# A two-layer hybrid decoder step: scan rows broadcast by TensorE, a three-slot ring up to the experts, and a few smaller moves

## The chip, the cores and the metric

The kernel runs on one core of one Trainium2 chip. The metric is the device time of one execution in microseconds. All arithmetic is fp32. Engines: TensorE (PE, with its weight loads PEld), VectorE (DVE), ScalarE (ACT), GpSimd (POOL) and SyncE (SP), whose queue issues most transfers.

## The reference

One inference step of two layers over 320 tokens: a prompt of 256 and 8 sample sequences of 8 tokens. The model width is 1024.

```python
for i in range(DEPTH):                       # DEPTH = 2
    x = x + mixer(rmsnorm(x))                # SSD scan (16 heads) and retention (4 heads), then w_out
    x = x + cross_attend(rmsnorm(x))         # 4 heads, 256 memory tokens; samples have their own cached K/V
    x = x + hier_moe(rmsnorm(x))             # 16 experts, two per token
return rmsnorm(x)
```

What matters of the scan, for a chunk of tokens:

```python
a_cum = cumsum(dt * A)                                   # one value per head and token
Lmat = exp(where(causal, a_cum[l] - a_cum[s], -inf))     # per head: 128 x 128
y_diag = einsum('gls,ghls,sghp->lghp', CB, Lmat, xdt)
```

The kernel also returns the new states of both kinds, the convolution tails and the memory keys and values of the prompt.

## The kernel before

**Layout.** Activations lie feature-major: x and h are 128 partitions x 8 blocks x 320 tokens. A projection of 128 output features is `products`: eight matmuls (128x128 weights, 320 columns) into one PSUM bank. The profile counts two instructions for each fp32 matmul.

**The weight stream.** All weights, cached keys and values and sample states come from DRAM in one stream of "quads" of 2 MB, 84 per layer, in the order of use: 0 to 11 the input projections, 12 to 19 memory projections and states in turn, 20 to 23 the output projection (`Q_OUT`), 24 and 27 attention's queries, 25, 26, 28, 29 cached keys, 30 to 33 cached values, 34 and 35 attention's output projection, 36 to 83 the experts (`Q_MOE`), six per pair. SyncE's queue issues them strictly in that order, each after its slot is freed. Quads below 20 rotate over the 3 slots of `ring`; from 20 to 35 the kernel uses 4 slots, the fourth being `states_out`, which is free only when the state stores have landed (`s_store`), so quad 21 waits for them; the experts use 6, the last two in `work`. A freed slot is told by the first matmul behind the quad's last use (`free`, `first`).

**A layer on TensorE.** Eight value projections, of which the first runs before the sums of squares (`sums_of_squares`) of the norm; keys, queries, convolution input, gate z; transposes; then the scan. It has ten steps (`place_of`): four of prompt chunk 0, four of chunk 1, one for each half of the samples. A step handles 512 (head, token) pairs: 4 heads x 128 tokens, or 16 x 32. Between the steps' own matmuls TensorE does one projection of the gate g (steps 0 to 7) or of the memory keys (8 and 9). After the scan come retention, the sample states (the "state stage" below), output projection, attention and experts.

**A scan step.** VectorE's `differences(step)` needs the row `a_cum[h, l]` of its 512 pairs on all 128 partitions (`bc`) and subtracts the column value; ScalarE takes the exp (L1387, for chunk 1 also of `bc` itself, L1386); VectorE multiplies by the masked scores (L1795) and, for chunk 1, by C (L1801), which signals `s_lm`; TensorE then runs the step's matmuls (L764, L767), which signal `s_y`. The differences of step k+1 come ahead of the product of step k. The row gets onto all partitions so: GpSimd's queue writes `acum_row` to the DRAM tensor `flat`, and then for each step reads one row of 512 back with a partition step of zero (L2182), into one of two buffers; for steps from 2 on it first waits for `s_exp` of the step two back.

**Norm at a layer's start.** ScalarE squares x into h, VectorE adds the eight blocks into rstd (L1615, signal `s_acc0`), and one matmul with ones sums over partitions (L544). For the final norm eight accumulating matmuls (L548) do both.

**The start and the end.** The queue loads x, parameters and the first constants, then quad 0 in four pieces of 512 KB with own signals, so that each of the first projections waits for its piece alone. At the end it stores y in four pieces as the normed blocks come.

## Time and profile before

| what | us |
|---|---|
| median of 3 runs (1604.76 to 1609.58) | 1605.87 |
| the profiled execution | 1604.76 |
| its span, first to last instruction | 1603.0 |
| TensorE matmul busy in it | 1535.9 |
| mean granted TensorE clock (1 is full, 2.4 GHz) | 0.989 |

The profiled execution is one of the three. The span leaves out what lies around the program, 1.8 us here. A busy TensorE row has a modelled end, so start-to-start times say more than the mean of one instruction.

### The profile page before, as it was taken

What the parts mean: (1) busy time and instruction counts of PE and PEld (TensorE: products, weight loads), DVE (VectorE), ACT (ScalarE), POOL (GpSimd) and SP (SyncE); (2) the same over time, 40 slices, a digit from 0 to 9 for tenths busy, and PEclk for the clock granted to TensorE, in tenths of its full rate; (3) what the DMA queues carried; (4) which work ended last, traced back from release to release, by engine and by line L of the source; (5) the groups of instructions that cost most, each with busy time, mean ns of one, the idle gap of its engine ahead of it and who ended that gap; (6) DMA issues with size and microseconds to landing.
All of it is one profiled execution on the core that took longest, in us unless ns stands there. A gap on an engine that the chain in (4) does not pass through costs nothing.

```text
span 1603.0 us, 20261 instructions
## 1 busy us (share of the span) xinstructions
PE 1535.9 (96%) x8652; PEld 979.8 (61%) x8652; DVE 539.6 (34%) x1110; ACT 292.4 (18%) x614; POOL 28.0 (2%) x56
## 2 busy tenths in 40 slices
PE   7999999899999999999999998998999999999997
PEld 5776668577766554445367776685776675444543
DVE  3304654561132411211323065636412423121122
ACT  2013322140121301001100142212311212000102
POOL 0000000000000000000000000000000000000000
PEclk9999999999999999999999999998999999999999
DMA  7233322884267599999723242329733757999991
GB/s 312 105 117 146 136 93 101 320 326 173 105 244 302 234 414 404 404 402 410 283 80 131 105 159 97 132 106 358 298 139 135 303 212 315 403 404 409 408 395 60
DMA packets 31262, 387.77 MB, mean 242 GB/s; under 512 B 3776, under 2 KB 4224, under 8 KB 6592
## 3 DMA queue, kind: packets, MB, share of 16 engines
q1 hardware_dynamic: 26048, 357.74, 56.8%
q0 software_dynamic: 5120, 28.69, 4.5%
q8 instruction: 70, 1.15, 0.3%
q14 instruction: 24, 0.20, 0.0%
HBM read 361.66 MB, written 24.75 MB: 241 GB/s over the span
## 4 chain that ended last, share of the span: by engine, by line
PE 92%; DVE 3%; DMA 2%; ACT 1%; DVEq 1%; issue 1%; ACTq 0%; SPq 0%
PE psum L563 38%; PE psum L1139 14%; PE psum L917 9%; PE psum L1159 7%; PE psum L1184 5%; PE psum L1114 4%; DMA ring<-stream 2%; PE psum L579 1%; PE psum L570 1%; PE psum L1125 1%; PE psum L951 1%; PE psum L996 1%; PE psum L1014 1%; PE psum L967 1%; PE psum L764 1%; PE psum L576 1%
## 5 line engine op out<-in xcount | busy, mean ns | idle before, releaser
L563 PE MATMUL psum<-h,ring 128*128 128x320 f32 x1664 | 458.9, 436 | 0.9 <-issue 0.9
L563 PEld LDWEIGHTS psum<-h,ring 128*128 128x128 f32 x1664 | 315.8, 191 | 135.7 <-issue 9.2
L1139 PE MATMUL psum<-ring,work 128*64 128x512 f32 x768 | 170.3, 592 | 1.4 <-ACT work L1529 1.4
L563 PE MATMUL psum<-mem,ring 128*128 128x256 f32 x512 | 120.6, 391 | 7.2 <-DMA ring<-stream 7.2
L1139 PEld LDWEIGHTS psum<-ring,work 128*64 128x64 f32 x768 | 55.0, 137 | 110.2 <-issue 108.5
L563 PEld LDWEIGHTS psum<-mem,ring 128*128 128x128 f32 x512 | 97.8, 195 | 28.2 <-DMA ring<-stream 8.3
L1159 PE MATMUL psum<-work 128*64 128x512 f32 x512 | 113.4, 595 | 0.7 <-ACT work L1540 0.7
L917 PE MATMUL psum<-work,ring 128*128 128x320 f32 x384 | 104.9, 433 | 0.9 <-ACT work L1306 0.9
L917 PEld LDWEIGHTS psum<-work,ring 128*128 128x128 f32 x384 | 72.3, 190 | 30.9 <-ACT work L1306 1.8
L563 PE MATMUL psum<-work,ring 128*128 128x320 f32 x256 | 71.9, 443 | 11.7 <-DMA ring<-stream 10.5
L2062 DVE TENSOR_TENSOR x<-x,psum 128x320 f32<-128x320 f32 x128 | 62.5, 488 | 54.9 <-PE psum L1184 49.2
L1159 PEld LDWEIGHTS psum<-work 128*64 128x64 f32 x512 | 35.3, 137 | 67.5 <-issue 66.3
L1594 DVE TENSOR_TENSOR x<-x,psum 128x320 f32<-128x320 f32 x32 | 15.6, 488 | 175.7 <-PE psum L917 123.6
L1184 PE MATMUL psum<-work 128*128 128x320 f32 x256 | 73.2, 439 | 0.5 <-issue 0.5
L563 PEld LDWEIGHTS psum<-work,ring 128*128 128x128 f32 x256 | 49.8, 195 | 33.0 <-issue 13.7
L2107 DVE TENSOR_TENSOR work<-work,psum 128x512 f32<-128x512 f32 x16 | 11.0, 688 | 173.4 <-ACT work L1538 173.4
L1114 PEld LDWEIGHTS psum<-work 128*128 128x128 f32 x512 | 60.0, 196 | 13.7 <-issue 13.7
L1184 PEld LDWEIGHTS psum<-work 128*128 128x128 f32 x256 | 47.2, 190 | 31.5 <-issue 13.6
L1114 PE MATMUL psum<-work 128*128 128x128 f32 x512 | 63.0, 283 | 2.2 <-DVE work L2053 2.2
L1538 ACT ACTIVATE work<-psum 128x512 f32<-128x512 f32 x16 | 9.6, 597 | 285.6 <-PE psum L1139 285.6
L1139 PE MATMUL psum<-states_out,work 128*64 128x512 f32 x256 | 58.4, 598 | 0.0
L1326 ACT ACTIVATE work<-psum 128x256 f32<-128x256 f32 x24 | 9.2, 385 | 216.8 <-PE psum L563 216.8
(296 smaller groups left out, 1387.6 us busy)
## 6 DMA issues: line engine op xcount, KB each, us to landing
ring<-stream SPq DMA_DIRECT2D x111, 2048.0 KB, 11.0
work<-stream SPq DMA_DIRECT2D x32, 2048.0 KB, 9.9
states_out<-stream SPq DMA_DIRECT2D x24, 2048.0 KB, 9.6
st_out<-states_out POOLq DMA_DIRECT2D x12, 1024.0 KB, 11.4
st_out<-work POOLq DMA_DIRECT2D x6, 1024.0 KB, 7.5
work<-acum_flat POOLq DMA_DIRECT2D x10, 256.0 KB, 3.9
k_mem<-acum_flat POOLq DMA_DIRECT2D x10, 256.0 KB, 3.5
ring<-stream SPq DMA_DIRECT2D x4, 512.0 KB, 9.2
```

Source lines behind the costliest of these rows:

```text
L563: mm = pe.matmul(out, w[:, a:a + P], rhs[:, j, :], start=(j == 0), stop=(j == KD - 1))
L570: mm = pe.transpose(o, i, ident[0:i.shape[0], 0:i.shape[0]])
L576: return pe.transpose(out, src[:, cols(t)], ident)
L579: mm = pe.matmul(out[32 * j:32 * j + DS, :], src[:, own:own + DS], ident, start=True, stop=True, skip_group_check=True)
L764: mm = pe.matmul(o, x_of[t][:, hd * HD:(hd + 1) * HD], dec[:, 0, hh * n:(hh + 1) * n], start=True, stop=(t != 1), skip_group_check=True)
L917: mm = pe.matmul(psum[:, j % 4, 0:T], w[:, a:a + P], src, start=(i == 0), stop=(i == 15))
L951: mm = pe.matmul(psum[:, t, rr * M:(rr + 1) * M], q_all[:, k, tok(t)], k_mem[:, k, :], start=(c == 0), stop=(c == 1))
L1114: mm = pe.matmul(psum[:, 4 + half, i * P:(i + 1) * P], h_tok[:, t, j * P:(j + 1) * P], chosen[:, p, t, :], start=(i + t == 0), stop=False, ...
L1139: mm = pe.matmul(psum[ab * CAP:(ab + 1) * CAP, up, :], h_packed[:, p % 2, k, ab * CAP:(ab + 1) * CAP], w[:, a:a + BANK], start=(k == 0), s ...
L1159: mm = pe.matmul(psum[ab * CAP:(ab + 1) * CAP, 2 + half, :], hidden_t[:, f, ab * CAP:(ab + 1) * CAP], w[:, a:a + BANK], start=(f == 0), st ...
L1184: pe.matmul(psum[:, SPREAD[j % 4], 0:T], y_pair[:, j * P:(j + 1) * P], picked_t, start=True, stop=True).then_inc(s_spread, 1)
L2062: dve.tensor_tensor(x[:, j, :], x[:, j, :], psum[:, SPREAD[j % 4], 0:T], ALU.add)\
```

## The change

Five things:

1. The scan's rows no longer go through DRAM. VectorE builds, for each step, a block of 16 partitions x 512 that is zero outside the row of the right head (`head_rows_of`: `acum_row` times the identity, both repeated), in one buffer; TensorE multiplies ones (16 rows x 128 columns) with it and so has the row on all partitions of PSUM bank 5 or 7 (`broadcast`). Two of these stand ahead of the loop, the others two steps ahead inside it, behind the step's projection. VectorE and ScalarE read PSUM.
2. Quads 20 to 35 rotate over the 3 ring slots as those before do; the experts use the six slots in the order 0 to 5. The wait for the state stores moves from quad 21 to quad 39.
3. Quad 0 comes as one transfer, and the first constants go ahead of x.
4. The sums of squares at a layer's start are eight accumulating matmuls; VectorE's adds are gone.
5. y is stored in two halves from GpSimd's queue.

```diff
 def slot_of(q):
-    if q < Q_OUT:
-        return q % RING
-    return (2, 3, 0, 1)[(q - Q_OUT) % 4] if q < Q_MOE else (2, 3, 0, 1, 4, 5)[(q - Q_MOE) % WIDER]
+    return q % RING if q < Q_MOE else (q - Q_MOE) % WIDER
...
+            sp.dma_start(cst[:, 0:FIRST], consts[:, 0:FIRST]).then_inc(s_const, 16)
             sp.dma_start(x[:], x_in).then_inc(s_const, 16)
             sp.dma_start(par[:], params.rearrange("l p n -> p l n")).then_inc(s_const, 16)
-            sp.dma_start(cst[:, 0:FIRST], consts[:, 0:FIRST]).then_inc(s_const, 16)
...
-                    if q == SLOTS.index(3):
+                    if q == Q_MOE + RING:
                         for i in range(3):
                             sp.wait_ge(s_store[i], 16 * STORES[i] * (L + 1))
-                    if q == SLOTS.index(4):
+                    if q == Q_MOE + RING + 1:
                         sp.wait_ge(s_ottout, (L + 1) * 4)
                         sp.wait_ge(s_mvstore, 16 * (L + 1))
-                    if L + q == 0:
-                        for i in range(3):
-                            sp.dma_start(slots[s][:, i * SLAB:(i + 1) * SLAB], stream[q][:, i * SLAB:(i + 1) * SLAB])\
-                                .then_inc(s_slab[i], 16)
-                        sp.dma_start(slots[s][:, 3 * SLAB:], stream[q][:, 3 * SLAB:]).then_inc(loaded[s], 16)
-                    else:
-                        sp.dma_start(slots[s], stream[L * QUADS + q]).then_inc(loaded[s], 16)
+                    sp.dma_start(slots[s], stream[L * QUADS + q]).then_inc(loaded[s], 16)
...
-            for i in range(4):
-                c = slice(i * KD // 4, (i + 1) * KD // 4)
-                sp.wait_ge(s_h, DEPTH * KD + (i + 1) * KD // 4)
-                sp.dma_start(y_out[:, c, :], h[:, c, :]).then_inc(s_ystore, 16)
-            sp.wait_ge(s_ystore, 64)
...
-                if k == 0 and L < DEPTH:
-                    pe.wait_ge(s_acc0, L + 1)
-                    mm = pe.matmul(psum[:, sum_bank(L, k), 0:T], ones, rstd[:], start=True, stop=True)
-                elif k == 0:
+                if k == 0:
...
+                def broadcast(step):
+                    if step in (0, 4, 8):
+                        scores_cb(step // 4)
+                    pe.wait_ge(s_rows, L * 10 + step + 1)
+                    if step >= 2:
+                        pe.wait_ge(s_exp, L * 10 + step - 1)
+                    pe.matmul(psum[:, (5, 7)[step % 2], 0:BANK], ones[0:H, :], rows[0:H, :], start=True, stop=True)\
+                        .then_inc(s_bc, 1)
...
-                scores_cb(0)
+                broadcast(0)
+                broadcast(1)
...
-                    if step in (2, 6):
-                        scores_cb((step + 2) // 4)
+                    if step + 2 < 10:
+                        broadcast(step + 2)
...
-                        act.activation(dec[:, 1, :], bc_of[step % 2], ACT.Exp)
+                        act.activation(dec[:, 1, :], psum[:, (5, 7)[step % 2], :], ACT.Exp)
...
-                for j in range(1, KD):
-                    dve.wait_ge(s_sq, L * NNORM * KD + j + 1)
-                    dve.drain()
-                    ins = dve.tensor_tensor(rstd[:], h[:, 0, :] if j == 1 else rstd[:], h[:, j, :], ALU.add)
-                ins.then_inc(s_acc0, 1)
...
+                def head_rows_of(step):
+
+                    t, i = place_of(step)
+                    hb, n = heads_of(t)[0], LN[t]
+                    dve.tensor_tensor(rows[0:H, :].rearrange("p (h l) -> p h l", h=hb),
+                                      acum_row[0:H, cols(t)].unsqueeze(1).broadcast_to([H, hb, n]),
+                                      ident[0:H, i * hb:(i + 1) * hb].unsqueeze(2).broadcast_to([H, hb, n]), ALU.mult)\
+                        .then_inc(s_rows, 1)
...
-                    dve.wait_ge(s_bc[step % 2], 16 * (L * 5 + step // 2 + 1))
-                    bc = bc_of[step % 2].rearrange("p (h l) -> p h l", h=hb)
+                    bc = psum[:, (5, 7)[step % 2], :].rearrange("p (h l) -> p h l", h=hb)
...
+                head_rows_of(0)
                 times_dt(0)
+                dve.wait_ge(s_bc, L * 10 + 1)
+                head_rows_of(1)
                 differences(0)
...
                     if step + 1 < 10:
+                        dve.wait_ge(s_bc, L * 10 + step + 2)
+                        if step + 2 < 10:
+                            head_rows_of(step + 2)
                         differences(step + 1)
...
-                for step in range(10):
-                    if step >= 2:
-                        pool.wait_ge(s_exp, L * 10 + step - 1)
-                    pool.dma_start(bc_of[step % 2], flat[L, step].unsqueeze(0).broadcast_to([P, BANK]))\
-                        .then_inc(s_bc[step % 2], 16)
-                    if step == 1:
-                        pool.dma_start(conv_out[L], conv_tail[:]).then_inc(s_tstore, 16)
+                pool.dma_start(conv_out[L], conv_tail[:]).then_inc(s_tstore, 16)
...
+            for i in range(2):
+                c = slice(i * KD // 2, (i + 1) * KD // 2)
+                pool.wait_ge(s_h, DEPTH * KD + (i + 1) * KD // 2)
+                pool.dma_start(y_out[:, c, :], h[:, c, :]).then_inc(s_ystore, 16)
+            pool.wait_ge(s_ystore, 32)
```

## Rows read from the trace of the kernel before

**Rows 1.** The page, part 1: busy us, share of the span, instructions.

```profile
PE 1535.9 (96%) x8652; PEld 979.8 (61%) x8652; DVE 539.6 (34%) x1110; ACT 292.4 (18%) x614; POOL 28.0 (2%) x56
```

**Rows 2.** The page, part 4: the chain that ended last, shares by engine.

```profile
PE 92%; DVE 3%; DMA 2%; ACT 1%; DVEq 1%; issue 1%; ACTq 0%; SPq 0%
```

**Rows 3.** Timeline of layer 0's scan: start us, us, what, count [idle before it <-releaser].

```profile
189.38 1.23 DVE L1767 TENSOR_TENSOR work<-work,head_tok 128x1024 f32<-128x1024 f32 x1 [1.19 <-ACT work L1320]
...
189.91 4.47 PE L563 MATMUL psum<-h,ring 128*128 128x320 f32 x16
...
194.99 4.57 PE L563 MATMUL psum<-h,ring 128*128 128x320 f32 x16
...
199.10 0.88 DVE L1753 TENSOR_SCALAR work<-work,head_tok 128x128 f32<-128x128 f32 x4 [4.78 <-DMA work<-acum_flat]
...
200.88 0.69 DVE L1795 TENSOR_TENSOR k_mem<-k_mem,cbm 128x512 f32<-128x512 f32 x1
...
201.66 0.66 PE L764 MATMUL psum<-k_mem,work 128*64 128x128 f32 x8 [2.09 <-DVEq L1803]
...
202.24 6.27 PE L563 MATMUL psum<-h,ring 128*128 128x320 f32 x16
...
218.97 1.88 PE L704 MATMUL psum<-work 128*128 128x512 f32 x4
...
221.97 0.45 PE L764 MATMUL psum<-work 128*64 128x128 f32 x4 [1.11 <-ACT states_out L1401]
```

**Rows 4.** Windows of layer 0's scan and both state stages; PEclk is the granted clock.

```profile
189.40:242.50 53.10, 49.87 (x348) 33.87 (x348) 27.18 (x78) 14.53 (x29) 4.35 (x8) 0.97 0.34 120
...
274.00:344.00 70.00, 61.86 (x417) 44.73 (x416) 41.18 (x38) 19.47 (x23) 5.34 (x10) 0.95 0.82 304
1063.00:1133.00 70.00, 64.19 (x414) 45.10 (x414) 40.78 (x37) 19.31 (x23) 5.34 (x10) 0.90 0.81 303
```

**Rows 5.** The chain, layer 0's first expert pair: start us, us, what, instructions.

```profile
551.59 13.95 PE psum L1139 x64
```

**Rows 6.** Start: the first matmuls, and the last piece of quad 0 (L500).

```profile
10.53 6.76 PE L563 MATMUL psum<-work,ring 128*128 128x320 f32 x16 [10.53 <-DMA ring<-stream]
...
L500 SPq DMA_DIRECT2D ring<-stream x1: 505/505/505, 3.9 to 3.9; - x1
...
DMA to landing us min/median/max: 10.3/10.3/10.3
```

**Rows 7.** Timeline of layer 1's start.

```profile
799.70 4.54 PE L563 MATMUL psum<-work,ring 128*128 128x320 f32 x16 [1.15 <-DVE work L1588]
...
805.78 0.81 PE L544 MATMUL psum<-rstd,cst 128*128 128x320 f32 x2 [1.53 <-DVE rstd L1615]
```

**Rows 8.** Timeline of layer 0's attention, TensorE.

```profile
451.81 17.49 PE L563 MATMUL psum<-h,ring 128*128 128x320 f32 x64
...
491.61 1.91 PE L1014 MATMUL psum<-states_out,work 128*8 128x256 f32 x32
...
499.35 34.69 PE L563 MATMUL psum<-h,ring 128*128 128x320 f32 x128 [0.43 <-issue]
```

**Rows 9.** L502's landings for quads issued at 445.3, 485.4, 487.0 and 1234.5, in order.

```profile
DMA to landing us min/median/max: 8.8/8.8/8.8
...
DMA to landing us min/median/max: 9.7/9.7/9.7
...
DMA to landing us min/median/max: 13.4/13.4/13.4
...
DMA to landing us min/median/max: 7.8/7.8/7.8
```

**Rows 10.** Stores by line, KB each, us to landing; below GpSimd's state stores (L2191).

```profile
y_out<-h SPq DMA_DIRECT2D x4, 320.0 KB, 2.2
...
acum_flat<-head_rows POOLq DMA_DIRECT2D x4, 8.0 KB, 1.9
...
DMA to landing us min/median/max: 4.2/11.1/13.4
```

More of the change, by code:

```diff
@@ L74 @@
 assert Q_MOE % RING == 0 and (QUADS - Q_MOE) % WIDER == 0
-assert (Q_MOE - Q_OUT) % 4 == 0
+LATER = (QUADS - Q_MOE) // WIDER
 def slot_of(q):
-    if q < Q_OUT:
-        return q % RING
-    return (2, 3, 0, 1)[(q - Q_OUT) % 4] if q < Q_MOE else (2, 3, 0, 1, 4, 5)[(q - Q_MOE) % WIDER]
-SLOTS = [slot_of(q) for q in range(QUADS)]
+    return q % RING if q < Q_MOE else (q - Q_MOE) % WIDER
 def use_of(L, q):
-    return L * SLOTS.count(slot_of(q)) + SLOTS[:q].count(slot_of(q))
+    own = (Q_MOE // RING if slot_of(q) < RING else 0)
+    return L * (own + LATER) + (q // RING if q < Q_MOE else own + (q - Q_MOE) // WIDER)
 XW = CW - 1 + SEQ + DB * (CW - 1 + DS)
@@ L233, in build @@
         k_of = [k_tok[:, t, :] for t in range(3)] + [k_last]
-        flat = nc.dram_tensor("acum_flat", (DEPTH, 10, BANK), F32, kind="Internal").ap()
-        bc_of = [work[:, 6144:6656], k_mem[:].rearrange("p a b -> p (a b)")[:, 512:1024]]
+        rows = work[:, 6144:6656]
         wide = view(work, 5376, 3, GB * P)
@@ L300, in build @@
         freed = [sem(f"s_freed{s}") for s in range(WIDER)]
-        s_slab = [sem(f"s_slab{i}") for i in range(3)]
         s_sq = sem("s_sq")
         s_acc = sem("s_acc")
-        s_acc0 = sem("s_acc0")
         s_sum = sem("s_sum")
@@ L320, in build @@
         s_cb = sem("s_cb")
-        s_flat = sem("s_flat")
-        s_bc = [sem(f"s_bc{i}") for i in range(2)]
+        s_rows = sem("s_rows")
+        s_bc = sem("s_bc")
         s_diff = sem("s_diff")
@@ L595, in project @@
                     for c in chunks:
-                        if L + q0 == 0 and c < 3:
-                            pe.wait_ge(s_slab[c], 16)
-                            w = slots[0]
-                        else:
-                            w = quad(pe, L, q0 + c // 4)
+                        w = quad(pe, L, q0 + c // 4)
                         if n_proj >= 4:
@@ L2167, in _ @@
             for L in range(DEPTH):
-                pool.wait_ge(s_dtv, (L + 1) * 4)
-                for t in range(2):
-                    pool.dma_start(flat[L, 4 * t:4 * t + 4].rearrange("i (h l) -> (i h) l", h=4),
-                                   acum_row[0:H, cols(t)]).then_inc(s_flat, 16)
-                for gb in range(GB):
-                    pool.dma_start(flat[L, 8 + gb].rearrange("(h l) -> h l", h=H), acum_row[0:H, cols(2 + gb)])\
-                        .then_inc(s_flat, 16)
-                pool.wait_ge(s_raw_free, L + 1)
-                pool.wait_ge(s_flat, 64 * (L + 1))
-                if L > 0:
-                    pool.wait_ge(s_mkstore, 16 * L)
-                for step in range(10):
-                    if step >= 2:
-                        pool.wait_ge(s_exp, L * 10 + step - 1)
-                    pool.dma_start(bc_of[step % 2], flat[L, step].unsqueeze(0).broadcast_to([P, BANK]))\
-                        .then_inc(s_bc[step % 2], 16)
-                    if step == 1:
-                        pool.dma_start(conv_out[L], conv_tail[:]).then_inc(s_tstore, 16)
+                pool.wait_ge(s_raw_free, L + 1)
+                pool.dma_start(conv_out[L], conv_tail[:]).then_inc(s_tstore, 16)
                 pool.wait_ge(s_csout, L * 2 + 2)
```

## The prediction

> **What bounds the kernel now.** I read the busy shares first [rows 1]: TensorE is busy for 1535.9 of 1603.0 us. Then the chain of work that ended last [rows 2]: 92% of it is TensorE. So a microsecond added to or taken from TensorE's stream counts in full, and other work counts only where TensorE waits for it. The next question is where it waits, so I read the timeline stage by stage around what the diff touches: the ten scan steps [rows 3], the kernel's start [rows 6], the start of layer 1 [rows 7], attention's ring [rows 8, 9] and the end [rows 10]. The windows [rows 4] give the state stage that follows the scan.
>
> TensorE's prices: 64 instructions (32 matmuls, two instructions each) of 320 columns take 17.49 us [rows 8], 0.545 us a matmul. Two matmuls of 512 columns (L704) take 1.88 us with their tail [rows 3]; by columns one is 0.545 x 512 / 320 = 0.87 us.
>
> **1. Broadcast by TensorE instead of through DRAM.** Today the stage has two costs that go. In step 1 VectorE waits 4.78 us for a landing. Step 0 takes 194.99 - 189.91 = 5.08 us, step 1 takes 202.24 - 194.99 = 7.25 [rows 3], so 2.2 us of TensorE go there. Right after it the granted clock halves (0.97 for the whole window, [rows 4]): the projection at 202.24 takes 6.27 us instead of 4.57, 1.7 more. In all 3.9 us a layer go.
>
> Added: ten 512-column matmuls a layer. Eight lie inside the steps' loop, 0.87 each plus 0.05 of issue: 7.4 us. In step 4 TensorE idles 1.11 us for ScalarE's state copy (221.97); the broadcast of step 6 fills 0.9 of that. The first two stand ahead of the first projection. VectorE is free at 189.38; row block 0 costs 0.6 (the nearest row is the 512-element product L1795, 0.69 with its tail), the product L1767 1.23, row block 1 0.6, then the second broadcast 0.87 and two handoffs of 0.1. The projection begins at 189.38 + 3.5 = 192.9, not 189.91: 3.0 us. The first broadcast and the scores lie in this. Net: 7.4 - 0.9 + 3.0 - 3.9 = 5.6 us a layer, **11.2 us**.
>
> The trace has no 16-row, 512-column matmul. From below: the 64-column instructions of L1139 run 64 in 13.95 us [rows 5], 0.22 each, so a pair at 0.44. From above: half of L704's 1.88, 0.94. I take 0.87, as the shape differs from L704 only in rows. That puts the pair of layers between 2 x (4.0 - 0.5 + 2.6 - 3.9) = 4.4 and 2 x (8.0 - 0.9 + 3.2 - 3.9) = 12.8 us.
>
> L704's rows show the cost following the columns streamed. The Trainium skill, "TensorE: Matmul & The Clock Gate", section "Why this matters for your kernels", says that a lone matmul of 32 contraction rows takes as long as one of 128; by it few rows save nothing and the term stays at 11.2 us; were the cost to follow rows, it would fall to the lower end or beneath.
>
> VectorE's ten row blocks beyond the lead-in cost nothing: in the scan's window it is busy 27.18 of 53.10 us [rows 4], and 8 x 0.69 = 5.5 more fit into steps that are over 5.9 us long. After the previous step's matmuls it must do the difference (0.88), the skip and one or two products (0.69 each at most), about 3 us, while TensorE spends 4.36 + 0.87 there. If the cover were gone they would cost up to 0.7 a step. GpSimd loses 14 DMAs a layer; nobody waits for what remains behind them. The convolution store goes out earlier and nothing needs it before the experts.
>
> **2. Sums of squares at a layer's start.** Eight matmuls replace seven VectorE adds and one matmul. In layer 0: 7 x 0.545 = 3.8 us; what follows them (ln, exp, values) has three projections of cover. In layer 1 TensorE now idles 1.53 us for the adds [rows 7]: the sum ends at 805.78 + 0.55 = 806.33. After: the first projection ends at 799.70 + 4.36 = 804.06, eight matmuls later it is 808.42, so 2.1. Together **5.9 us** (5 to 6.5). The freed adds save nothing else.
>
> **3. First load.** The first 512 KB piece lets TensorE start at 10.53; the fourth lands at 3.90 + 10.3 = 14.2 [rows 6]. As one transfer all 2 MB must land: **3.6 us** (2.3 if fewer issues and larger pieces help by 1.3, up to 3.9). The constants moved ahead change nothing, since all three wait on one count. The slow first matmuls (16 in 6.76 us) only shift.
>
> **4. Three slots instead of four in output projection and attention.** A quad goes out when the quad three, not four, ahead of it is freed. In the output projection each transfer has a whole quad of work as cover (32 matmuls, 17 us): nothing. Of attention's ten quads I take eight as covered, 31 and 32 with little to spare; two are not. Quad 27 (second half of the queries) would be issued at the instant when quad 28 is now, 445.3; that one takes 8.8 us and lands at 454.1, but the projection wants it at 451.81: 2.3 us. In layer 1 the same transfer takes 7.8: 1.3 us [rows 8, 9]. Quad 33 (last cache values) would go at the instant of quad 34's, 485.4, taking 9.7 us to 495.1, while its matmuls want it at 491.61: 3.5 us in each layer, whatever the earlier shift. In the scan an idle of 2.09 us was followed by the half clock at a cost of 6.27 - 4.57 = 1.7 us [rows 3], so I add 1.7 a layer here; in a good case it is nothing, in a bad one 3.4. Late next would be quad 34: today's quad 35 goes at that instant, 487.0 + 13.4 = 500.4, wanted at 499.35 + 3.5 before any other shift, so in time. The wait for the stores moves from quad 21 to quad 39, where the stores have long landed; quads 38 to 41 then go out in a burst after the last attention projection (499.35 + 34.69 = 534.0, and 7 of shift) and the first expert matmul comes 551.59 - 534.0 = 17.5 us later [rows 5]. The expert stage keeps six slots in another order. Sum: 2.3 + 1.3 + 2 x 3.5 + 2 x 1.7 = **14.3 us** (8.6 to 18).
>
> **5. Last store.** Two 640 KB transfers on GpSimd's queue replace four of 320 KB on SyncE's. The latter land in 2.2 us [rows 10]. On GpSimd's queue 8 KB take 1.9 and the fastest 1 MB 4.2 [rows 10]; linearly 640 KB take 3.3: **1.1 us** (0.3 to 2).
>
> Sum: 11.2 + 5.9 + 3.6 + 14.3 + 1.1 = 36.1. The profiled execution took 1604.76 us (span 1603.0), the lowest of three whose median is 1605.87. Predicted: 1604.76 + 36.1 = 1640.9. The low ends give 4.4 + 5 + 2.3 + 8.6 + 0.3 = 20.6, the high ends 12.8 + 6.5 + 3.9 + 18 + 2 = 43.2.
>
> **The rivals.**
> A: the ring's stalls don't come, because three slots still cover each transfer. For it: TensorE never waits for attention's quads now. Against: the landing times above. 1640.9 - 14.3 = 1626.6. Chance 0.13.
> B: broadcasts of few rows are cheap (0.44). Then the scan adds 4.4: 1640.9 - 6.8 = 1634.1. Chance 0.1.
> C: VectorE becomes the bound in the scan. Its inputs now come from PSUM, and a row block is added. For it: step 4 has the scaling (1.23), a mask product, a row block, the skip and two products (at most 0.69 each) and the difference (0.88) in a row, 5.6 us; against: TensorE has 4.36 + 1.88 + 0.87 = 7.1 there. If a microsecond in each of the 16 steps came out: 1657. Chance 0.07.
> The difference step now handles 4 x 128 elements in 0.88 us [rows 3]. The Trainium skill, "VectorE: DVE Perf Modes", section "Why PSUM operands drop a tier", says that fp32 input from PSUM loses the doubled rate that SBUF input has; no row here shows that operation from PSUM. By it the difference would take longer, though hardly the 1.5 us that step 4 has left; without it C would get less than 0.07.
> D, on the other side: the state stage's stalls (274 to 344, 1063 to 1133) vanish as the transfers meet other neighbours. Its price is idle time 8.1 + 5.8 and half-clock loss 0.05 x 70 + 0.10 x 70 = 10.5, so 24.4 us [rows 4]. It decides (within 0.3% or faster) only once everything else costs under 24.4 + 4.8 = 29: at 1640.9 - 24.4 = 1616.5 it is still slower, at the low ends it reaches 1604.8 + 20.6 - 24.4 = 1601.0. Against it: those waits hang on transfers that the change doesn't touch. Chance 0.03.
> The forecast itself: 0.67.
>
> **How the numbers follow.** The likeliest case is the sum, 1641. The range goes from 1624, rival A with the first load at its low end, to 1650, the high ends (1648) and a little of C. 0.3% is 4.8 us, about what measurement can tell from no change. Faster needs D at its full price with all else low: 0.01. Within 0.3%: 0.02. Slower: 0.97.
>
> **What would show it.** Right: 16 more broadcast matmuls of some 0.87 us in the steps, no idle of 2 us at step 1, G projections beginning some 3 us after the scores, steps of about 6 us; TensorE waiting for ring transfers at quads 27 and 33 and the half clock after the second; first matmul near 14.2; eight matmuls at L1's start with no idle before them. Wrong: broadcasts with a start-to-start time near 0.4; no ring wait in attention; VectorE as releaser of the scan's matmuls; a changed state stage.

## The result

The changed kernel is slower: 1656.59 us median of 4 runs (1656.04 to 1657.82) against 1606.3 (4 runs, 1604.76 to 1609.58); ratio 1.0311, 95% interval 1.0293 to 1.033. The forecast was 1641 with a range of 1624 to 1650: its sign is right, its size is too small, and the time lies outside the range. The profiled execution took 1652.09 us, span 1650.3, 47.3 more than the span before; it is the lowest of five. The others have a mean granted clock of 0.978 to 0.980 in place of its 0.982, and 0.003 x 1650 = 5 us is what separates them from it.

The page of the changed kernel, part 1 (against [rows 1]) and the chain's shares (against [rows 2]):

```profile
PE 1574.4 (95%) x8720; PEld 996.9 (60%) x8720; DVE 548.9 (33%) x1116; ACT 291.7 (18%) x614; POOL 14.2 (1%) x30
...
PE 91%; DMA 4%; DVE 2%; ACT 1%; DVEq 1%; issue 1%; SPq 0%; POOL 0%; ACTq 0%; POOLq 0%
```

TensorE is still the bound. It is busy 38.5 us longer and idle 8.8 us longer; transfers rise from 2% of the chain to 4%. The distance from the first matmul of each stage to that of the next (us, worked out from the timelines of the two profiled executions; the forecast beside it) says where the 47.3 us lie. Attention's own output projection, between attention's row and the router's, takes 34.62 us in both layers of both kernels and is left out:

| stage | layer 0 | layer 1 | measured | forecast |
|---|---|---|---|---|
| first matmul | 10.53 to 12.96 | | +2.4 | +3.6 |
| layer start to scan | 178.87 to 182.84 | 178.45 to 180.42 | +5.9 | +5.9 |
| scan | 53.15 to 63.16 | 53.09 to 63.06 | +20.0 | +11.2 |
| state stage | 112.23 to 111.60 | 112.69 to 112.51 | -0.8 | 0 |
| output projection | 70.77 to 70.77 | 70.77 to 70.77 | 0 | 0 |
| attention | 73.81 to 80.34 | 73.81 to 79.94 | +12.7 | +14.3 |
| router | 17.61 to 20.43 | 19.24 to 20.24 | +3.8 | 0 |
| experts and end | 248.12 to 248.12 | 260.61 to 263.91 | +3.3 | +1.1 |

The scan of layer 0 on TensorE (columns: start us, us, what, count, idle before it <-releaser), against [rows 3]:

```profile
195.80 0.68 PE L651 MATMUL psum<-work 128*128 128x128 f32 x4 [0.44 <-issue]
196.53 1.12 PE L661 MATMUL psum<-work,cst 16*128 16x512 f32 x2
198.42 1.76 PE L661 MATMUL psum<-work,cst 16*128 16x512 f32 x2 [0.77 <-DVE work L1714]
200.12 7.27 PE L544 MATMUL psum<-h,ring 128*128 128x320 f32 x16
207.31 1.12 PE L661 MATMUL psum<-work,cst 16*128 16x512 f32 x2
208.37 0.66 PE L752 MATMUL psum<-work 128*64 128x128 f32 x8
...
234.05 1.12 PE L661 MATMUL psum<-work,cst 16*128 16x512 f32 x2
235.23 0.45 PE L752 MATMUL psum<-work 128*64 128x128 f32 x4
```

The same in windows (us, busy time of PE, PEld, DVE, ACT, POOL, then the granted clock, the DMA share and GB/s), against [rows 4]:

```profile
195.80:258.96 63.16, 62.28 (x368) 37.52 (x368) 35.47 (x88) 14.37 (x29) 0.00 (x0) 0.95 0.18 67
195.80:212.00 16.20, 15.38 (x45) 8.47 (x46) 9.59 (x25) 2.87 (x4) 0.00 (x0) 0.79 0.35 130
212.00:258.96 46.96, 46.90 (x324) 29.05 (x322) 25.88 (x63) 11.50 (x25) 0.00 (x0) 1.00 0.12 46
```

The reader is to see three things. The 2 us wait in step 1 is gone. A broadcast takes 208.37 - 207.31 = 1.06 us from start to next start. And the clock is at half, 1.2 GHz, for part of the first 16.2 us: 16.2 x (1 - 0.79) = 3.4 us are lost there, and none after 212. The first projection needs 7.19 us where 4.5 is the price at full clock.

VectorE in the same stage, a difference and a later row block:

```profile
198.30 1.11 DVE L1743 TENSOR_SCALAR work<-psum,head_tok 128x128 f32<-128x128 f32 x4
...
208.47 0.68 DVE L1714 TENSOR_TENSOR work<-head_rows,cst 16x512 f32<-16x512 f32 x1 [5.58 <-PE psum L661]
```

It waits 5.58 us for TensorE, not the reverse. Beyond the lead-in no matmul of the steps has VectorE as releaser.

The rest, on TensorE's timeline: the start ([rows 6]), layer 1's start ([rows 7]), and the waits for quads 27 and 33 of layer 0 ([rows 8]):

```profile
12.96 6.97 PE L544 MATMUL psum<-work,ring 128*128 128x320 f32 x16 [12.96 <-DMA ring<-stream]
...
468.87 17.50 PE L544 MATMUL psum<-h,ring 128*128 128x320 f32 x64 [1.20 <-DMA ring<-stream]
...
512.28 3.16 PE L1002 MATMUL psum<-ring,work 128*8 128x256 f32 x32 [3.41 <-DMA ring<-stream]
...
829.22 4.47 PE L529 MATMUL psum<-h,cst 128*128 128x320 f32 x16
```

L529 has no idle time in front of it any more. L1002's second half takes 3.16 us where its first, just before, takes 1.91: the half clock sits behind the 3.41 us wait, as forecast. Quad 33 of layer 0 was issued at 502.51. The time from that issue to its landing (L491), then the y stores and theirs, against [rows 9, 10]:

```profile
DMA to landing us min/median/max: 9.7/9.7/9.7
...
L2179 POOL DMA_DIRECT2D y_out<-h x2: 533/533/533, 1642.7 to 1644.5; - x2
...
DMA to landing us min/median/max: 3.2/3.2/3.2
```

502.51 + 9.7 = 512.2, and its matmuls start at 512.28. The last y transfer lands at 1644.5 + 3.2 = 1647.7, but the span ends at 1650.3. Before, it was 1600.4 + 2.2 = 1602.6 with the end at 1603.0.

### The profile page after: what moved, and what is told of

It reads as the page before. It is cut to its first block, busy times and chain, and to the rows that moved or that the text cites. A ratio compares the mean times of both kernels' runs of the same rounds, so it can differ in the third digit from the quotient of the medians.

```text
span 1650.3 us, 20355 instructions
## 1 busy us (share of the span) xinstructions
PE 1574.4 (95%) x8720; PEld 996.9 (60%) x8720; DVE 548.9 (33%) x1116; ACT 291.7 (18%) x614; POOL 14.2 (1%) x30
## 4 chain that ended last, share of the span: by engine, by line
PE 91%; DMA 4%; DVE 2%; ACT 1%; DVEq 1%; issue 1%; SPq 0%; POOL 0%; ACTq 0%; POOLq 0%
PE psum L544 38%; PE psum L1127 13%; PE psum L905 8%; PE psum L1147 7%; PE psum L1172 4%; DMA ring<-stream 4%; PE psum L1102 4%; PE psum L661 1%; PE psum L560 1%; PE psum L551 1%; PE psum L1113 1%; PE psum L984 1%; PE psum L529 1%; PE psum L752 1%; PE psum L1002 1%; PE psum L557 1%
## 5 line engine op out<-in xcount | busy, mean ns | idle before, releaser
L905 PE MATMUL psum<-work,ring 128*128 128x320 f32 x512 | 139.7, 433 | 0.9 <-ACT work L1294 0.9
L905 PEld LDWEIGHTS psum<-work,ring 128*128 128x128 f32 x512 | 96.5, 190 | 40.7 <-ACT work L1294 1.8
L544 PE MATMUL psum<-work,ring 128*128 128x320 f32 x256 | 72.1, 444 | 14.1 <-DMA ring<-stream 13.0
L1102 PEld LDWEIGHTS psum<-work 128*128 128x128 f32 x512 | 63.4, 205 | 13.7 <-issue 13.7
L544 PEld LDWEIGHTS psum<-work,ring 128*128 128x128 f32 x256 | 49.9, 196 | 35.6 <-issue 16.3
L1172 PEld LDWEIGHTS psum<-work 128*128 128x128 f32 x256 | 47.2, 190 | 31.5 <-issue 13.6
## 6 DMA issues: line engine op xcount, KB each, us to landing
states_out<-stream SPq DMA_DIRECT2D x16, 2048.0 KB, 12.7
```

Source lines behind the costliest of these rows:

```text
L544: mm = pe.matmul(out, w[:, a:a + P], rhs[:, j, :], start=(j == 0), stop=(j == KD - 1))
L905: mm = pe.matmul(psum[:, j % 4, 0:T], w[:, a:a + P], src, start=(i == 0), stop=(i == 15))
L1102: mm = pe.matmul(psum[:, 4 + half, i * P:(i + 1) * P], h_tok[:, t, j * P:(j + 1) * P], chosen[:, p, t, :], start=(i + t == 0), stop=False, ...
L1172: pe.matmul(psum[:, SPREAD[j % 4], 0:T], y_pair[:, j * P:(j + 1) * P], picked_t, start=True, stop=True).then_inc(s_spread, 1)
```

## The experiments

**One part at a time.** Three kernels, each the kernel before with one part of the diff: the scan (part 1), the ring (part 2), and parts 3 to 5.

The scan part:

```diff
-        bc_of = [work[:, 6144:6656], k_mem[:].rearrange("p a b -> p (a b)")[:, 512:1024]]
+        rows = work[:, 6144:6656]
...
+                broadcast(0)
+                broadcast(1)
                 for step in range(10):
...
+                    if step + 2 < 10:
+                        broadcast(step + 2)
```

> The kernel before with the first of the five edits alone (rows of the scan broadcast by TensorE). Theory S (the scan itself costs 10 us a layer, as the two traces read side by side say: 63.2 against 53.1 us from the scores to the first memory projection): +20 us, about 1626, and the half clock right behind the lead-in, 6.8 us long, in both layers. Rival T (the step prices of the forecast hold, 5.6 us a layer, and the rest comes from what the other edits do to the clock): +11 us, about 1617, with the clock full behind the lead-in.

Measured: 1630.85 us median (1625.06 to 1631.81), ratio 1.0147 (1.013 to 1.0164). Scans 61.47 and 61.51 us, +8.4 each. In step 0 the clock is at half again, but for 3.4 us of time, so 1.7 us are lost: 59.8 us at full clock. Layer 1's scores and first projection, 3.67 us apart:

```profile
990.39 0.68 PE L673 MATMUL psum<-work 128*128 128x128 f32 x4 [0.44 <-issue]
...
994.06 6.27 PE L562 MATMUL psum<-h,ring 128*128 128x320 f32 x16
```

So the time is near theory S, by its size, but with half of its half clock. The profiled execution, at 1625.06 us, is 5.4 us below the next of the four: the scans' 16.8 us are read from it, while the medians differ by 23.5, and where the other 6.7 lie no trace shows (in the profile the first router takes 20.44 us, 2.8 more than in the profile of the kernel before).

The ring part:

```diff
-    if q < Q_OUT:
-        return q % RING
-    return (2, 3, 0, 1)[(q - Q_OUT) % 4] if q < Q_MOE else (2, 3, 0, 1, 4, 5)[(q - Q_MOE) % WIDER]
+    return q % RING if q < Q_MOE else (q - Q_MOE) % WIDER
```

> The kernel before with the second edit alone (three slots for quads 20 to 35). Theory (two ring waits a layer, at quads 27 and 33, and one spell of half clock behind the second): 6.0 to 6.5 us a layer in attention, +12 to 13 us, about 1619. If the router's longer time in the changed kernel (20.4 and 20.2 against 17.6 and 19.2 us) is the ring's doing, through the burst of quads 38 to 41, it is 20 us here too and the total +16; if it is the clock's chance, the router stays at 17.6 and 19.2. Rival (the waits come only from the shift that the other edits make): no wait in attention, +0.

Measured: 1620.06 us (1618.68 to 1621.87), ratio 1.0075 (1.0058 to 1.0092). Attention's stretch goes from 73.8 to 79.95 and 81.20 us; the output projection stays at 70.77. The routers take 20.24 and 20.28 us here, but 20.44 and 19.24 in the kernel with the scan part, which has the old ring: the longer router is not the ring's doing.

The small parts:

```diff
-            for i in range(4):
-                c = slice(i * KD // 4, (i + 1) * KD // 4)
-                sp.wait_ge(s_h, DEPTH * KD + (i + 1) * KD // 4)
-                sp.dma_start(y_out[:, c, :], h[:, c, :]).then_inc(s_ystore, 16)
...
-                if k == 0 and L < DEPTH:
-                    pe.wait_ge(s_acc0, L + 1)
-                    mm = pe.matmul(psum[:, sum_bank(L, k), 0:T], ones, rstd[:], start=True, stop=True)
-                elif k == 0:
+                if k == 0:
```

> The kernel before with edits 3, 4 and 5 together (first load in one piece and constants first; eight accumulating matmuls at a layer's start; y stored in two halves from GpSimd). They lie at three places, so the profile shows each: start +2.4 us, layer 0's sums +4.0, layer 1's +2.0, end +3.3: +11.7 us, about 1618. By the forecast's terms 3.6 + 3.8 + 2.1 + 1.1 = 10.6. Rival for the end: the store itself costs 1 us and the rest is GpSimd's way out of the program, so the span after the last landing grows by about 2 us.

Measured: 1622.70 us (1620.99 to 1624.33), ratio 1.0091 (1.0074 to 1.0107). First matmul at 12.84, layer starts +4.1 and +2.0, and the stretch from layer 1's experts to the end 267.0 in place of 260.6. That last one is the surprise. Against the kernel before, run beside them, the medians of the three parts are 23.5 + 12.7 + 15.3 = 51.5 us longer, that of the whole 50.3: the parts add up within their intervals (some 2.5 us each), so no part hides another by more than that.

**Who owns the tail.** The small parts without the fifth: y in two halves, but from SyncE's queue.

```diff
-            for i in range(2):
-                c = slice(i * KD // 2, (i + 1) * KD // 2)
-                pool.wait_ge(s_h, DEPTH * KD + (i + 1) * KD // 2)
-                pool.dma_start(y_out[:, c, :], h[:, c, :]).then_inc(s_ystore, 16)
+            for i in range(2):
+                c = slice(i * KD // 2, (i + 1) * KD // 2)
+                sp.wait_ge(s_h, DEPTH * KD + (i + 1) * KD // 2)
+                sp.dma_start(y_out[:, c, :], h[:, c, :]).then_inc(s_ystore, 16)
```

> The kernel before with edits 3 and 4, and y stored in two halves, but from SyncE's queue. With GpSimd's queue the span ended 2.6 us after the last landing in the changed kernel (1644.5 + 3.2 = 1647.7, span 1650.3) and 4.9 us after it in the kernel with edits 3 to 5 (1617.6, span 1622.5), against 0.4 us with SyncE's queue before. If that tail belongs to GpSimd's queue, it is 0.4 us again here and the end of the kernel falls from 267.0 to about 261 us after the first expert matmul of layer 1. If it belongs to the larger pieces, it stays.

The y stores of the kernel with all small parts, then of this one:

```profile
L2175 POOL DMA_DIRECT2D y_out<-h x2: 533/533/533, 1611.9 to 1613.7; - x2
...
DMA to landing us min/median/max: 3.2/3.5/3.9
```

```profile
L515 SPq DMA_DIRECT2D y_out<-h x2: 343/347/351, 1609.8 to 1611.6; - x2
...
DMA to landing us min/median/max: 2.9/2.9/2.9
```

From GpSimd: landed at 1613.7 + 3.9 = 1617.6, end of the span at 1622.5, so 4.9 us behind the last landing. From SyncE: 1611.6 + 2.9 = 1614.5, end at 1615.0, 0.5 us. One time, 1616.75 us, and the last stretch is 261.3. So in these executions the tail goes with ending on GpSimd's queue, and the size of the pieces is worth 0.7 us (2.9 against 2.2). Why it is 4.9 us in one kernel and 2.6 in another is open.

**What a broadcast costs.** Twice each, the first overwritten:

```diff
+                    pe.matmul(psum[:, (5, 7)[step % 2], 0:BANK], ones[0:H, :], rows[0:H, :], start=True, stop=True)
                     pe.matmul(psum[:, (5, 7)[step % 2], 0:BANK], ones[0:H, :], rows[0:H, :], start=True, stop=True)\
                         .then_inc(s_bc, 1)
```

> The changed kernel with each of the ten broadcast matmuls issued twice. In the changed kernel a broadcast takes 1.05 us from its start to the start of the step's own matmuls, where the forecast had 0.92. If a 16-row matmul of 512 columns streams at the rate of L704's (0.86), the second of the pair adds 0.86 us, and 0.2 us of the 1.05 is the change from a 16-row tile to the next; then a step grows by 0.86 and the eight in the loop by 6.9 us a layer. If the few rows themselves make it slower, the second adds 1.05. If few rows were cheap, under 0.5.

```profile
209.74 1.12 PE L661 MATMUL psum<-work,cst 16*128 16x512 f32 x2
210.71 1.02 PE L662 MATMUL psum<-work,cst 16*128 16x512 f32 x2
211.65 0.66 PE L753 MATMUL psum<-work 128*64 128x128 f32 x8
212.24 4.58 PE L544 MATMUL psum<-h,ring 128*128 128x320 f32 x16
...
216.75 1.12 PE L661 MATMUL psum<-work,cst 16*128 16x512 f32 x2
```

One time, 1671.42 us. The step is 216.75 - 209.74 = 7.01 us long against 6.15 (213.46 - 207.31 in the changed kernel), so a second broadcast behind the first adds 0.86 us.

Then with all 128 rows, the rows below the 16th zero:

```diff
-                    pe.matmul(psum[:, (5, 7)[step % 2], 0:BANK], ones[0:H, :], rows[0:H, :], start=True, stop=True)\
+                    pe.matmul(psum[:, (5, 7)[step % 2], 0:BANK], ones, rows[:, :], start=True, stop=True)\
...
+                dve.memset(rows[:, :], 0.0)
+                dve.drain()
                 head_rows_of(0)
```

> The changed kernel with the broadcast over all 128 rows (the row buffer is cleared once a layer, so the sum is the same). If the switch between a 16-row tile and the full array costs the 0.2 us, the broadcast falls from 1.05 to about 0.87 us a step and each layer's scan by about 1.5 us, less what the clearing adds to the lead-in (0.3 to 0.5). If it is the wait and issue ahead of a lone matmul, it stays at 1.05.

```profile
203.75 1.02 PE L661 MATMUL psum<-work,cst 128*128 128x512 f32 x2
204.71 0.66 PE L752 MATMUL psum<-work 128*64 128x128 f32 x8
205.29 4.57 PE L544 MATMUL psum<-h,ring 128*128 128x320 f32 x16
209.70 1.02 PE L661 MATMUL psum<-work,cst 128*128 128x512 f32 x2
```

One time, 1653.71 us. The step is 209.70 - 203.75 = 5.95 us. The broadcast is 0.96 from start to next, and the one of 16 rows 1.06; from the projection's start to the next broadcast's it is 4.41 us here and 4.51 in the changed kernel. So such a step is 0.2 us longer with a 16-row matmul than with a 128-row one. This holds in four of the eight intervals from one broadcast of the loop to the next or to the scan's end; in the others the difference is 0 to 0.1 us (behind matmuls that are 8 columns wide both kinds take 1.05), and it comes to 0.9 us a layer, where 1.5 was expected. The Trainium skill, "TensorE: Matmul & The Clock Gate", section "Why this matters for your kernels", says that 32 rows save no time over 128; the trace agrees, and goes past it: 16 rows took 1.06 us, 128 took 0.96.

**VectorE's share of the lead-in.** Two row buffers, and the second block ahead of the product with the time steps:

```diff
+        rows_at = [work[:, 6144:6656], k_mem[:].rearrange("p a b -> p (a b)")[:, 512:1024]]
...
                 head_rows_of(0)
+                head_rows_of(1)
                 times_dt(0)
                 dve.wait_ge(s_bc, L * 10 + 1)
-                head_rows_of(1)
                 differences(0)
```

> The changed kernel with two buffers for the row blocks, so that both blocks are built ahead of the scaling by dt and the first two broadcasts run back to back. If idle time in the lead-in is what lets the clock fall (0.77 us between the two broadcasts), the clock stays full and a layer gains 0.8 of idle, 0.5 of delay and 3.4 of half clock, 4.7 in all, about 1647. If the clock falls from the thin stretch ahead of it (transposes of 8 and 16 columns with waits between), the spell of half clock stays and a layer gains only 1.3: about 1654.

```profile
196.27 0.68 PE L651 MATMUL psum<-work 128*128 128x128 f32 x4 [0.44 <-issue]
197.00 1.12 PE L661 MATMUL psum<-work,cst 16*128 16x512 f32 x2
197.96 1.02 PE L661 MATMUL psum<-k_mem,cst 16*128 16x512 f32 x2
198.91 4.57 PE L544 MATMUL psum<-h,ring 128*128 128x320 f32 x16
```

Measured: 1650.15 us (1649.14 to 1650.62), ratio 1.0266 (1.0249 to 1.0283), against 1.0311 for the changed kernel. The projection follows the scores by 2.64 us and not 4.32. Scans 58.78 and 60.47 us; the first runs at full clock throughout, the second loses 1.7. The time lies between the two that were expected, and neither holds in both layers.

**What precedes the half clock.** The kernel before once more, unedited:

> The kernel before, unchanged, for a second profile. The router (first routing matmul to first expert matmul) took 17.6 us in layer 0 of the kernel before and 20.4 in the changed one. Theory (chance): whether TensorE's clock halves there differs from one execution to the next of one program, so the second profile shows another value in at least one of the places where the clock is near falling (lead into the scan, state stage, router), each off by 1.6 to 3.4 us, and the span lies between 1603 and 1607. Rival (the change's doing): all stages repeat within 0.2 us.

One time, 1606.70. Its scan of layer 1 has the same 1.98 us idle in step 1 as the one before (2.02), yet no half clock behind it: 51.36 us, not 53.09. Its router takes 19.24 us, not 17.61, with the same idle times:

```profile
991.42 0.66 PE L764 MATMUL psum<-k_mem,work 128*64 128x128 f32 x8 [1.98 <-DVEq L1803]
992.00 4.58 PE L563 MATMUL psum<-h,ring 128*128 128x320 f32 x16
...
543.20 0.41 PE L1094 MATMUL psum<-work,cst 128*128 128x32 f32 x2 [1.53 <-DVEq L2040]
...
545.49 5.44 PE L1114 MATMUL psum<-work 128*128 128x128 f32 x32 [1.10 <-DVE work L2053]
```

That last line took 3.81 us in the profile before and takes 6.63 in that of the changed kernel. So in these two places an execution may or may not be charged, 1.6 to 2.8 us a time.

The changed kernel once more, unedited:

> The changed kernel once more, unedited. If its half clock in the scan is a matter of the kernel, each layer's scan is again 63.1 +/- 0.2 us; if it is chance, it varies by 1.7 or 3.4 us, as the router stage and scan 1 of the kernel before did from one profile to the next.

One time, 1659.22; its scans are 63.15 and 63.01 us, as in the first profile (63.16, 63.06). In both profiles of this kernel the half clock comes in both layers. (Attention took 79.42 and 83.31, the state stage 116.00 and 114.58: these vary.)

The changed kernel with its lead-in's idle time filled by unused matmuls, nothing taken out:

```diff
+                pe.wait_ge(s_tout[0], turned_by(L, 8))
+                fill(psum[:, 4, 0:T], h[:, 0, :], 3)
                 pe.wait_ge(s_silu, (L + 1) * CC)
...
                 broadcast(0)
+                fill(psum[:, 6, 0:T], h[:, 0, :], 1)
                 broadcast(1)
```

> The changed kernel with 3 unused matmuls of 320 columns before the wait ahead of the scan and one between the first two broadcasts, where TensorE idles 0.77 us. The forecast let the scan's half clock vanish; it was measured at 6.8 us of half clock a layer. If the idle time of the new lead-in is what precedes it, the spell goes and each scan falls from 63.1 to 59.8 us, the time from 1656.6 to 1650. Rival: the spell comes all the same, for what lies around the lead-in is thin anyway; then 1656 to 1658.

```profile
195.75:212.00 16.25, 16.17 (x48) 8.92 (x49) 9.59 (x25) 2.87 (x4) 0.00 (x0) 0.79 0.35 130
```

Measured: 1654.8 us (1652.79 to 1658.13), ratio 1.0295 (1.0275 to 1.0316), which overlaps the changed kernel's. TensorE is busy for 16.17 of 16.25 us and the clock is still 0.79, and it is so in layer 1 too. Idle time in the lead-in is not what brings this spell.

The second broadcast moved behind step 0's projection:

```diff
                 broadcast(0)
-                broadcast(1)
...
                         project(Q_G, [step], banks=2)
+                        if step == 0:
+                            broadcast(1)
```

> The changed kernel with the second broadcast of each layer placed behind step 0's gate projection instead of ahead of it. The lead-in then holds one 16-row broadcast, no idle 0.77 us for VectorE's second row block, and the projection starts at some 197.6 instead of 200.12 us. Theory: the long stretch of small matmuls ahead of the projection (16 columns, 16 rows, 128 columns, from 191.6 to 200.1 us) is what precedes the half clock; shortened, the spell goes as in the kernel before, whose step 0 runs at the full clock: scans of 63.1 - 0.8 - 3.4 = 58.9 us, the time 8 us below the changed kernel's, 1648. Rival: the spell hangs on the 16-row broadcasts themselves, wherever they stand; then only the 0.8 to 1.6 us of idle time and slow broadcast go, and the time is 1653 to 1655.

```profile
195.13:212.00 16.87, 15.16 (x44) 8.67 (x45) 9.65 (x25) 2.98 (x4) 0.00 (x0) 0.80 0.34 125
```

Measured: 1656.1 us (1653.28 to 1658.02), ratio 1.0279 (1.0259 to 1.03). Both theories missed. The 0.77 us of idle time came back behind the projection, with 0.90 more for VectorE's difference, and 6.8 us of half clock came all the same, in layer 0 in two pieces (from 197.5 and 207.7 us), in layer 1 in one (from 1016.7): scans 64.16 and 63.82.

**The wait that the change removes, removed otherwise.** The kernel before, with a third buffer for the rows:

```diff
-        bc_of = [work[:, 6144:6656], k_mem[:].rearrange("p a b -> p (a b)")[:, 512:1024]]
+        bc_of = [work[:, 6144:6656], k_mem[:].rearrange("p a b -> p (a b)")[:, 512:1024],
+                 k_mem[:].rearrange("p a b -> p (a b)")[:, 0:512]]
+        BC = [0, 1, 2, 0, 1, 2, 0, 1, 0, 1]
...
-                    if step >= 2:
-                        pool.wait_ge(s_exp, L * 10 + step - 1)
+                    if BC[step] in BC[:step]:
+                        before = max(s for s in range(step) if BC[s] == BC[step])
+                        pool.wait_ge(s_exp, L * 10 + before + 1)
```

> The kernel before with a third buffer for the rows that come back through DRAM, so that step 2's row is read without waiting for step 0's exponentials and step 1's row goes out no later. If the landing of a row in step 1 is what costs the scan its 2.1 us of idle time, and the half clock behind it its 1.7 us, both layers' scan stages fall from 53.1 to 49.3 us and the time by some 7 us, to 1599 us. Rival 1: the row's own trip through DRAM (store, then read) sets the wait, not the buffers; then it stays in 53.1 +/- 0.5 and the time is the same. Rival 2: the idle time goes but the half clock stays; then -4 us, 1602.

```profile
188.74:238.04 49.30, 48.17 (x349) 32.99 (x349) 27.24 (x78) 14.44 (x29) 3.81 (x7) 1.00 0.36 123
```

Measured: 1598.11 us (1596.15 to 1599.59, 6 runs) against 1607.68 (11 runs), ratio 0.9939 (0.9925 to 0.9952). Both scans fall from 53.1 to 49.30 us and run at full clock. This version beats both kernels. The two scans give 7.6 us of the 9.6 between the medians. VectorE's 4.78 us of waiting for one landing ([rows 3]) was a matter of when a buffer came free. GpSimd's issue of step 2's row in the kernel before, and the second and third rows in this one:

```profile
193.82 0.54 POOL L2182 DMA_DIRECT2D work<-acum_flat  x1 [9.42 <-ACTq L1388]
```

```profile
182.59 1.13 POOL L2185 DMA_DIRECT2D k_mem<-acum_flat  x2
```

With the third buffer the row is asked for some 10 us earlier, and the trip through DRAM costs TensorE nothing. (The edit also moves the convolution's store behind the third row; before, it was issued at 183.85, long before the row, and held nothing up.)

Two additions to it. The sum of squares taken one projection later:

```diff
                 project(Q_V, [0], src=x_gained, gained=L * NNORM)
+                project(Q_V, [1], src=x_gained)
                 sums_of_squares(L, 0)
-                project(Q_V, range(1, 8), src=x_gained)
+                project(Q_V, range(2, 8), src=x_gained)
```

> The kernel before with the third row buffer and with the sum of squares at a layer's start taken behind the second value projection, not the first. If TensorE's 1.53 us of idle time in layer 1 is VectorE's adds arriving late, it goes, and the time is 1.5 us below the kernel with three row buffers alone, with the start-to-scan stretch of layer 1 at 176.9 in place of 178.45 us. Rival: the values wait for the reciprocal root that hangs on this sum, and what is saved comes back as a wait one projection later: no change.

Measured: 1599.06 us (1596.71 to 1601.41), ratio 0.9944 (0.993 to 0.9959). The stretch fell as expected, from 178.45 to 176.65, but the total shows nothing of it: a state stage of 115.98 us in layer 1, against 112.75, took more than it gave in the profiled execution. Not to be told from the three buffers alone.

And unused matmuls where TensorE waits (also ahead of the scan's lead-in and at a second place in the router):

```diff
+                        if c == 8:
+                            fill(memory_out(c), mem[:, 0, :], 8)
+                        w = quad(pe, L, Q_MEM[c // 4])
...
                 turn_h(5)
+                fill(psum[:, 6, 0:T], x_routed[:, 0, :], 3)
```

> The kernel before with the third row buffer and with unused matmuls (their results are overwritten or never read) put where TensorE waits: 3 of 320 columns before the last wait of the scan's lead-in, 8 of 256 before quad 17, 3 and 2 of 320 in the router. They add no work that anything waits for as long as they fit into the idle time. If idle time is what precedes the half clock, the spells at 203, 309, 1070 and 1094 us and their like (1.7 to 5 us each in time lost) go, and the time falls by up to 13 us against the kernel before, to some 1590. Rival: the clock falls there whether TensorE idles or not; then it stands within 1 us of the kernel with three row buffers alone.

```profile
540.85 1.32 PE L587 MATMUL psum<-work,cst 128*128 128x320 f32 x4
542.11 3.81 PE L1125 MATMUL psum<-work 128*128 128x128 f32 x32
```

Measured: 1596.35 us (1595.6 to 1601.07), ratio 0.994 (0.9923 to 0.9956). The time at half clock, 2 x (1 - mean clock) of the span, falls from 38 to 13 us, the routers take 17.64 and 17.63 us where the three buffers alone have 19.24 and 20.32, and the mean clock goes from 0.988 to 0.996. But with the matmuls ahead of quad 17 the state stages stay at 112.6 and 113.0: idle time moved from one wait to the next. The profiled executions differ by 4.0 us, the medians by 1.8, and the intervals overlap: it is not shown to be faster than the three buffers alone.

## Why the forecast was too low

**What bounds the kernel** was right: what was put into TensorE's stream came out at the end, and the parts added up.

**The scan: the step that failed.** The term was 11.2 us and measured 20.0. Two steps of it missed.
- "In all 3.9 us a layer go": 2.2 of wait and 1.7 of half clock. The wait went. The forecast took the half clock for a consequence of that wait alone, and so let it vanish; it came back in the lead-in at twice the size, 3.4 us a layer. That is 2 x 3.4 = 6.8 us of the miss of 8.8. For the kernel before the premise held in one direction: with three buffers, and so without the wait, the clock stays at 1.00, but in one of its four profiled scans it stayed there with the wait too, so that even the 1.7 that was to go was not there each time. What failed is that the change's own lead-in was given no clock term. It is repeatable (the changed kernel's two profiles agree within 0.05 us in either layer).
- The sizes, 2 x 1.0 = 2.0 us. At full clock the scan takes 59.8 us against 51.5, +8.3, where the forecast's own terms make 7.4 - 0.9 + 3.0 - 2.2 = 7.3. A broadcast was taken at 0.92 with its issue and is 1.06, 0.14 x 8 = 1.1 us over the eight steps; the lead-in was taken at 3.5 us from scores to projection and is 3.67 at full clock, in the kernel with the scan part alone. The price was taken by columns from matmuls of full height; a step with a 128-row broadcast is 5.95 us long, one with 16 rows 6.15.

The cover held: VectorE's row blocks cost nothing in the steps, and step 4's idle 1.11 us is down to 235.23 - 234.05 - 1.06 = 0.1.

**Sums of squares** (5.9 forecast, 5.9 measured): right in both layers.

**First load** (3.6, measured 2.4): the low bound of 2.3 was the nearer one. The 2 MB transfer had landed by 12.96. No run parts the single transfer from the constants' new place.

**The ring** (14.3, measured 12.7): right in mechanism and place. Quad 27 waits 1.20 and 1.29 us (2.3 and 1.3 forecast), quad 33 waits 3.41 and 3.24 (3.5), and the half clock stands behind the second. The largest miss is quad 27 in layer 0: its landing took 7.7 us, not the 8.8 of quad 28 before.

**The router** (0, measured +3.8): half clock behind idle times that both kernels have. The kernel before shows 1.6 us of it in one profile and not in the other, and the eight routers of the four kernels with single parts take 19.2 to 20.4, so the 17.61 of the first profile is the exception, and most of this is which execution was profiled. That the changed kernel should pay it more often is not shown: its routers took 20.43 and 20.24, then 20.34 and 19.01 us; the kernel before had 17.61 and 19.24, then 19.24 and 20.43.

**Last store** (1.1, measured 3.3): the landing is 1.1 us later relative to the stage, as forecast: (1647.7 less 1602.6) less the 44.0 us by which layer 1's experts start later. The other 2.2 us are the time from the last landing to the end, 2.6 against 0.4, which the forecast did not have.

The misses add up: -1.2 + 8.8 - 0.8 - 1.6 + 3.8 + 2.2 = 11.2, and 36.1 + 11.2 = 47.3. The three that are negative hide 3.6 us of the others, by luck.

**The rivals.** A (no ring stalls) is out, by the ring rows. B (broadcasts of few rows at 0.44) is out: 1.06. C gave 1657, which is what was measured, but for a cause that did not act: VectorE releases no matmul of the steps. It rested on PSUM input: the difference of 4 x 128 elements takes 1.11 us in L1743 against 0.88 in [rows 3]. The Trainium skill, "VectorE: DVE Perf Modes", section "Why PSUM operands drop a tier", has fp32 from PSUM run slower than from SBUF; the trace agrees, by a quarter, and the difference is hidden behind TensorE's work. D (the state stage's stalls vanish) is out at -0.8 us.

**What stays open.** What brings the half clock in the changed kernel's lead-in. Idle time alone does not bring it (filled, it stayed), nor does the second broadcast's place alone (moved, it stayed); the two buffers, which take 3.67 - 2.64 = 1.0 us out of the lead-in at full clock, left none in one layer and half of it in the other; four broadcasts in place of two had 10.2 us of time at half clock in both layers. That points to the broadcasts, as does the kernel with the scan part alone, but no run had the lead-in of full height and without idle time together, and the kernel with 128 rows had no half clock in one layer and 6.8 us of it in the other (59.37 and 62.30 us).

## What to carry to other kernels

Before a wait for a DMA's landing is replaced by work of the engine that bounds the kernel, ask what held the DMA's issue: here a third buffer of 512 elements a partition took 9.6 us off, and the broadcast on TensorE put 23.5 on. Work moved onto the bounding engine counts in full, and the clock around it can fall: here it did in every profile of the changed kernel, for a reason that stayed open. So a new stretch of short, small matmuls gets a clock term of its own, from zero to twice the loss seen elsewhere in the kernel. And cost a ring by the landing times of the very quads that will be issued late: the two waits came where the landings put them, within 1.1 us.

## What the runs showed of the hardware

- A 16-row, 512-column matmul behind a full-height projection takes 1.06 us from start to next start, a 128-row one 0.96; behind matmuls 8 columns wide both take 1.05. A second 16-row one right behind the first adds 0.86.
- TensorE's clock fell to half while TensorE was busy for 16.17 of 16.25 us, in a stretch with small matmuls (the changed kernel, filled); and after the same 2 us of idle time it fell in one execution and not in another.
- A program whose last transfers are on GpSimd's queue ends 2.6 and 4.9 us after they have landed, on SyncE's queue 0.4 and 0.5 us.
